# Last u chunk kept ahead of the S5 input matrices, and the S5 powers made in the input stage

### Which function is being tuned?

```
uf   = u.reshape(bsz, L, 32 groups, 16)
abar = exp(dt * a)                                   # complex, 64 states per group
bb   = (abar - 1) / a * b
h    = einsum('blgc,gnc->blgn', uf, bb)
s[t] = abar * s[t-1] + h[t]                          # associative_scan over positions
y    = Re(einsum(s, c)) + d_skip * uf
```

### What does the change do?

Four edits. The last chunk of u tiles 0 to 2 is kept before the input matrices are begun, and the input matrices are made in three lots between keeping u, the rest of gs2 and the first gate. The squares of a^8 and its powers are made at the end of DVE's list of the input stage (`prepare_radius`) and no more at the start of the key stage; their scratch tiles are allocated for both stages. The w1 transposes stand between the attention-gate products on PE, two groups behind each, and ACT evicts them there. PE's v product g waits for the eviction of its own w1 group, not for that of the last one.

```diff
@@ key list of PSUM results (PE's order)
-    order += [("gs", i) for i in range(4)] + [("gb", i) for i in range(4)] + [("w1", i) for i in range(8)]
+    order += [("gs", i) for i in range(4)]
+    for i in range(4):
+        order += [("gb", i), ("w1", 2 * i), ("w1", 2 * i + 1)]
@@ ACT
-            for key in order:
+            act_order = [key for key in order if key != ("gb", 3)]
+            act_order.insert(act_order.index(("w1", 7)) + 1, ("gb", 3))
+            for key in act_order:
...
+                    if t == NU and c == 0:
+                        round_tile(m, act, TILE["gs2"])
                     if c == NCHUNK - 1:
-                        if t == NU:
-                            round_tile(m, act, TILE["gs2"])
                         ring.wait_emptied(act, n)
@@ PE, v products
                     if g2 == 0:
                         pe.wait_ge(u_moved, 16 * 2 * TC)
-                        ring.wait_emptied(pe, index["w1", 7])
+                    ring.wait_emptied(pe, index["w1", g2 // 2])
@@ DVE
+            def prepare_radius():
+                s1, s2, s3 = m.scratch[1:]
+                a8r, a8i = m.pw[:, TC, 0], m.pw[:, TC, 1]
+                tt(s2, a8r, a8r, ALU.mult)
+                c.link(tt(s3, a8i, a8i, ALU.mult))
+                c.link(tt(s2, s2, s3, ALU.add))
+                dve.tensor_scalar(s1, s2, 1e-30, None, ALU.max).then_inc(m.sq_ready, 1)
+
+                c.link(dve.tensor_copy(m.ap[:, 0], m.pw[:, TC]))
+                nl = m.ap.shape[1]
+                for l in range(nl - 1):
+                    xr, xi = m.ap[:, l, 0], m.ap[:, l, 1]
+                    tt(s2, xr, xr, ALU.mult)
+                    tt(s3, xi, xi, ALU.mult)
+                    c.link(dve.scalar_tensor_tensor(m.ap[:, l + 1, 1], xr, 2.0, xi, ALU.mult, ALU.mult))
+                    c.link(tt(m.ap[:, l + 1, 0], s2, s3, ALU.subtract))
...
-            turn_inputs(0, 2)
             keep_u(0, 2)
             keep_u(1, 2)
+            rest_tile(m, dve, TILE["gs1"])
             keep_u(2, 2)
-            rest_tile(m, dve, TILE["gs1"])
+            turn_inputs(0, 2)
+            keep_u(3, 0)
+            keep_u(3, 1)
+            rest_tile(m, dve, TILE["gs2"])
+            keep_u(3, 2)
             turn_inputs(2, 3)
-            keep_u(3, 0)
             turn_inputs(5, 2)
             dve.nop().then_inc(ba_ready, 1)
-            keep_u(3, 1)
-            keep_u(3, 2)
-            rest_tile(m, dve, TILE["gs2"])
...
             dve.tensor_copy(m.uq, m.uj[:, :, NCH - NYC:NCH]).then_inc(uq_done, 1)
+            prepare_radius()
```

More of the change, by code:

```diff
@@ L290, in kernel_program @@
         m.ap = states.take("a8_powers", 7 * 2 * G2).rearrange("p (k r g) -> p k r g", k=7, r=2)
+        m.scratch = [states.take(x, G2) for x in ("radius", "scratch1", "scratch2", "scratch3")]
+        m.sq_ready = sem("a8_squared")
         keys = Area(nc)
@@ L897, in key_stage @@
     turn = m.qT.rearrange("p k n -> p (k n)")[:, 0:2 * G2 * NWIN].rearrange("p (r g c) -> p r g c", r=2, g=G2)
-    radius, s1, s2, s3 = (area.take(x, G2) for x in ("radius", "s1", "s2", "s3"))
-    steps, sq_ready, root_ready, vc_done = (m.sem(x) for x in ("steps", "sq_ready", "root_ready", "vc_done"))
+    radius, s1, s2, s3 = m.scratch
+    steps, root_ready, vc_done = (m.sem(x) for x in ("steps", "root_ready", "vc_done"))
     squared, finished, inverted = m.sem("squared"), m.sem("finished"), m.sem("inverted")
@@ L1040, in scalar_part @@
         done = ring.emptied["act"]
-        act.wait_ge(sq_ready, 1)
+        act.wait_ge(m.sq_ready, 1)
         act.activation(radius, s1, ACT.Sqrt).then_inc(root_ready, 1)
@@ L1110, in vector_part @@
         a8r, a8i = m.pw[:, TC, 0], m.pw[:, TC, 1]
[L1111 to L1116, removed]
-        nl = m.ap.shape[1]
[L1118 to L1122, removed]
-            c.link(tt(m.ap[:, l + 1, 0], s2, s3, ALU.subtract))
+        nl = m.ap.shape[1]
         for l in range(nl):
```

### What does the profiler show before the change?

One profiled execution on the slowest core, in us unless ns is written; L12 is line 12 of the kernel. 1 busy time (PEld: TensorE's weight loads), 2 busy tenths in 40 slices (PEclk: granted clock), 3 DMA queues, 4 the chain that ended last, 5 costly groups with the idle time before them and its releaser, 6 DMA issues. The chain is left out here.

```text
span 469.1 us, 7641 instructions; the slowest of 8 cores (461.7 to 469.1 us)
## 1 busy us (share of the span) xinstructions
PE 388.6 (83%) x3003; PEld 351.4 (75%) x3003; DVE 344.8 (73%) x709; ACT 211.9 (45%) x379; POOL 71.1 (15%) x73
## 2 busy tenths in 40 slices
PE   0899996386979997699799968999987669889767
PEld 0899986375979997699696864566777569779457
DVE  7867994489069989556863187899935998977791
ACT  5755402235642200444533344778534457647830
POOL 1000021300220210138630020222000220000000
PEclk9999997697999999799899997899999899989979
DMA  8994179841046020013200014010008656752021
GB/s 229 325 328 154 68 208 111 219 144 48 3 49 131 14 88 2 0 46 91 91 1 0 1 42 138 1 46 1 3 1 246 224 185 181 252 197 90 1 89 46
DMA packets 16852, 48.06 MB, mean 102 GB/s; under 512 B 5504, under 2 KB 6016, under 8 KB 16672
## 3 DMA queue, kind: packets, MB, share of 16 engines
q1 hardware_dynamic: 15472, 43.24, 30.1%
q0 software_dynamic: 768, 2.16, 3.7%
q10 hardware_dynamic: 576, 2.16, 1.4%
HBM read 43.69 MB, written 2.69 MB: 99 GB/s over the span
## 5 line engine op out<-in xcount | busy, mean ns | idle before, releaser
L230 PE MATMUL wide<-x_hi,w_hi_a 128*128 128x352 f32 (+1 forms) x216 | 70.3, 326 | 25.9 <-DVE w_lo_a L216 25.9
L230 PE MATMUL wide<-x_lo,w_hi_a 128*128 128x352 f32 (+1 forms) x216 | 69.4, 321 | 0.0
L230 PE MATMUL wide<-x_hi,w_lo_a 128*128 128x352 f32 (+1 forms) x216 | 69.3, 321 | 0.0
L230 PEld LDWEIGHTS wide<-x_hi,w_hi_a 128*128 128x128 f32 x216 | 44.2, 205 | 26.4 <-DVE w_lo_a L216 13.1
L209 ACT ACTIVATE w_hi_a<-w_raw_a 128x1024 fp32r<-128x1024 f32 x32 | 33.4, 1050 | 42.5 <-DMA w_raw_a<-w_even 17.1
L1203 DVE RECIPROCAL squares<-squares 128x352 f32<-128x352 f32 (+1 forms) x16 | 34.0, 2123 | 14.7 <-ACT squares L1083 14.7
L230 PEld LDWEIGHTS wide<-x_lo,w_hi_a 128*128 128x128 f32 x216 | 44.2, 205 | 0.0
L230 PEld LDWEIGHTS wide<-x_hi,w_lo_a 128*128 128x128 f32 x216 | 44.1, 204 | 0.0
L216 POOL TENSOR_TENSOR w_lo_a<-w_raw_a,w_hi_a 128x1024 fp32r<-128x1024 f32 x13 | 33.7, 2600 | 61.5 <-ACT w_hi_a L209 61.5
L994 PE MATMUL wide<-w_hi_a,x_hi 128*128 128x256 f32 (+1 forms) x104 | 30.1, 289 | 8.7 <-DVE k_or_s L1099 6.3
L216 DVE TENSOR_TENSOR w_lo_a<-w_raw_a,w_hi_a 128x1024 fp32r<-128x1024 f32 x19 | 23.6, 1242 | 14.5 <-ACT w_hi_a L209 14.4
(11 more groups left out here) (374 smaller groups left out, 1070.3 us busy)
## 6 DMA issues: line engine op xcount, KB each, us to landing
w_raw_a<-w_even SPq DMA_DIRECT2D x24, 512.0 KB, 4.8
w_raw_b<-w_odd SPq DMA_DIRECT2D x12, 512.0 KB, 5.4
ca<-x_rows SPq DMA_DIRECT2D x8, 512.0 KB, 9.9
w_raw_a<-w_odd SPq DMA_DIRECT2D x6, 512.0 KB, 5.7
w_raw_b<-wo_odd SPq DMA_DIRECT2D x5, 512.0 KB, 4.3
x_ring<-x_cols SPq DMA_DIRECT2D x3, 704.0 KB, 8.9
k_or_s<-x_cols SPq DMA_DIRECT2D x3, 704.0 KB, 13.4
w_raw_a<-wo_even SPq DMA_DIRECT2D x4, 512.0 KB, 8.4
```

Source lines behind the costliest of these rows:

```text
L230: ins = nc.tensor.matmul(out, w[:, k], x[:, k, cols], start=(k == 0 and n == 0), stop=(k == KD - 1 and n == 2))
```

### How long did it take before?

| | us |
|---|---|
| median of 3 runs | 473.17 (471.05 to 476.67) |
| the profiled execution, its time | 470.88 |
| its span, slowest core (core 0) | 469.1 |
| PE, DVE, ACT, POOL busy | 388.6, 344.8, 211.9, 71.1 |
| input stage ends, by DVE's last operation | 133.0 |
| DVE evicts the first key product | 190.6 |

### Did it help?

Faster: a run takes 2.9% less time than it did.

| | before | after |
|---|---|---|
| median of 4 runs, us | 472.11 (470.73 to 476.67) | 459.23 (459.06 to 462.62) |
| ratio | | 0.971, 95% interval 0.9624 to 0.9795 |
| profiled execution: time, span | 470.88, 469.1 | 459.39, 457.6 |

The change makes the kernel faster by about 2.9%. The prediction said 457.8 and 453 to 467. The profiled executions differ by 11.5 us, where the sum promised 15.4. In some executions a few cores show a clock near 0.85 and a longer time, whatever the kernel; ratios leave these out, and a kernel with too few others has none.

What follows compares the result with a forecast made beforehand. DVE was taken to bound the key stage, and gb0's load behind POOL's moves to hold up the input stage. 8.5 + 1.2 + 4.3 + 1.4 = 15.4 us gave 455.5 beside 470.88, or 457.8 beside the median; range 453 to 467.

Steps and rivals of the forecast that it cites:

- Key stage, 4.3: Key stage: squares and powers leave DVE's path, 6.54 us less a re-charged 2.07 and a little more; 4.3 us gained (4.1 to 6.5).
- The collision: Key stage: DVE operations run too long beside POOL's rest of k0; 2.07 us charged again, now on the first tree operations.
- PE after the chain, 1.4: Key stage: PE's pause shrinks from 6.26 to about 2 us, so 24 matmuls run at full clock; 1.4 us gained.
- gb0, 10.2: Input stage: gb0's load is issued 8 us sooner, its rest ends at 79.3 instead of 89.47; 10.2 us gained.
- Rival 1: Loads wait until POOL's moves are drained: gb0 lands at 83.0, T gains 3.0, total 9.9 us, 463.3; chance 0.27.
- order of arrival: Input stage DMA: engines serve loads and moves as issued; gb0 lands at 76.9, behind about five of eight moves.
- rival 2: DMA queues share: gb0 and gb1 land before DVE wants them, 1.8 us not lost; 17.2 us gained, 456.0; chance 0.10.
- T, 8.5: Input stage, when `bb_kept`, for which ACT waits, is made: 8.5 us sooner, at 108.0 (10.2 - 1.8 + 1.1 - 1.0).
- M: Input stage: start of POOL's moves of u, at 63.3 us instead of 67.31 (61.9 to 64.6), with u2's store taking 5.
- The 1.17 idle for gb2 vanishes, its load follows gb1's directly: Input stage: DVE's 1.17 us wait ahead of the rest of gb2 disappears; counted as 1.1 us gained.
- From T to the bar, 1.2: End of input stage, from `bb_kept` to the barrier: fewer v products left for PE; 1.2 us gained (0.6 to 1.5).
- Rivals 3 and 4: Nothing gained before `bb_kept`, only 5.7 us, 467.5, chance 0.13; or PE stays at half clock, slower, 478, chance 0.04.

### Why was the prediction right, and where it was not?

- *Key stage, 4.3*: 4.2. The collision moved from the small operations to the tree as charged, 2.08 us (4.20 instead of 2.12), and went away with its partner.
- *PE after the chain, 1.4*: 1.2 as a mean, 5.7 us from key to reciprocal instead of 6.9. The pause of 1.82 us left PE at full clock, as the 24 matmuls show: 2.98 us instead of 4.3. The prediction had these at half clock throughout; that would be 5.1 us by the 0.21 from one to the next in the trace of before, where the clock rose after thirteen of them.
- *gb0, 10.2*: the rest begins at 78.1 on core 7 (78.8 as a mean), within a microsecond of the 78.1 that the working gives (79.3 less its length); as means it comes 9.1 us sooner. Rival 1 is out: on core 7 the load, issued at 66.2, landed at 72.1, while the last move landed at 84.4. Between the forecast's order of arrival and rival 2's sharing the runs don't decide cleanly. POOL had begun two to four of the moves when it was issued, not five as forecast. The load takes 5.9 to 12.1 us over the 24 cores of the changed kernel's three executions, where order of arrival gives 6.6 to 9.2 (4.6 for the first move, 1.8 for each further one, 1.5 for the load, less the 0.9 to 2.4 by which it is issued behind the first). With the moves behind it paced it takes 5.2 to 8.1 over sixteen cores of two kernels, where that order gives 5.4 to 7.1. On three of the 24 a move begun behind the load landed ahead of it. So what is issued later delays it too, which order of arrival excludes. The Trainium skill, DMA: Bandwidth & Descriptors, section "Queues, rings and completion order", has each DMA engine take packets from its queues in turn; that effect agrees with it. How much of the 11.4 to 12.9 us behind eight moves is turn-taking and how much waiting for what came first, no run here separates. The term came out nearly right, in part by luck, because by either order gb0 had landed before DVE wanted it.
- *T, 8.5: this is the term that failed.* T moved by 5.7 us as a mean, 4.7 between the two slowest cores. Two of its steps were wrong. *M*: u2's store took 7.0 us, not 5, so the moves began at 65.3, not 63.3, and gb1, which follows M, came at 86.7 instead of 85.2, 1.5 us. *"The 1.17 idle for gb2 vanishes, its load follows gb1's directly"*: gb2's rest came 2.5 us behind gb1's, where its own work and a direct load would make it 1.5. The prediction had moved the second lot of moves forward with everything else and never asked what it would stand in front of; held back, it let gb2 come 1.4 us behind gb1. The two make 2.5 of the 2.8 us missed. The 1.0 for v0 was right (0.95).
- *From T to the bar, 1.2*: 0.3 as a mean. Core 0 before and core 7 after alone would have read 1.7 and seemed to confirm the term, but in the first v ends at T + 7.9, the latest of its eight cores, and in the second at T + 6.2, next to the earliest. The working had PE at half clock for the first 4 us and knew of the pause; what it missed is that w1 between the gates, counted as a help, makes the pause longer, 3.6 to 5.2 us instead of 2.2, and with w1 back behind the gates the tail is 1.7 us shorter.
- *Rivals 3 and 4* are out: T moved, and the bar came 6.0 us sooner.

The sum was 4.0 us too large on the profiled execution (15.4, 11.4). That the predicted time was off by only 1.4 is luck: it added the 2.3 us by which the median of before lay above the profiled execution, while after the change the median lies 0.2 below it. The working of the chances has a slip: 0.88 for "faster by more" counts 0.05 of rival 3's 0.13, less than half of it and not most.

### What carries over to other kernels?

When a list is pulled forward, ask of every DMA in it what it will now stand ahead of, and add up the bytes between the first and the last load wanted: here each wait for a load that went came back in part at the next one. Pacing a bulk transfer that nobody needs yet is worth a trial: alone it brought 3.2 us, where reordering the input stage brought 5.9. Work done early by TensorE up to a full ring buys little if the engine then rests and comes back at half clock when it is wanted; on most cores where it started later and ran through, the tail was shorter. Read a step on all cores before you believe a microsecond of it.

### What did the runs show of the hardware?

- After a pause of 2.2 us TensorE came back at full clock on three cores of a kernel and at half clock on two (48 matmuls in 2.92 and 4.59 us); after 3.6 us and more it came back at half clock in the rows read of the v products.
- A load of 512 KB waits for moves that are still to come as well as for those ahead. With eight moves of 198 KB issued at once, the rest of gb1 began 20.5 to 23.3 us behind the first of them, when all eight had landed (at 18.2 to 21.1). With two moves in flight it began 18.6 to 21.4 us behind it, though two of the eight landed only at 22.2 us and after: a load got past a quarter of the moves and came only 1 to 2 us sooner.
- A DVE operation on 128x848 elements with two SBUF inputs took 4.20 us (two of them) beside a GpSimd tensor operation and 2.13 without it; two of 128x16 took 2.33 and 0.26.
- After a pause of 2.75 us 24 matmuls took 2.9 us at clock 1.00 on one core, and after one of 3.28 us 4.4 on another, where the clock fell to 0.50.
- An empty DVE instruction that carries a semaphore was over some 3.4 us before the operation that stands next in the list.
